# A new plan for a MoBA and retention block: a folded branch A, own steps in plain fp32, one pass of contexts

**Profiler page.** The page is one execution under the profiler, slowest core; times in us unless marked ns, Lnnn a source line. Parts: engine busy times, 40 slices in busy tenths (PEclk is TensorE's granted clock), DMA queues, the critical chain, the costliest instruction groups (busy, mean ns, idle before and its releaser), DMA issues.

```text
span 642.2 us, 7995 instructions; the slowest of 8 cores (623.4 to 642.2 us)
## 1 busy us (share of the span) xinstructions
PE 589.1 (92%) x2748; PEld 480.3 (75%) x2748; DVE 486.0 (76%) x546; ACT 399.0 (62%) x509; POOL 15.1 (2%) x12
## 2 busy tenths in 40 slices
PE   2999969999999999799999789999999989989984
PEld 2678747888888888578888678998999766756643
DVE  4788667765657476969877588888867998979856
ACT  3577455736545463476766656776767956867663
POOL 0000000000000003500000000000000000000000
PEclk9999968888888888799999799999999989979997
DMA  7839997676756669558898367997999999999970
GB/s 232 308 125 296 237 311 252 212 249 192 255 208 210 220 213 315 189 147 279 269 317 305 127 193 226 330 332 234 313 338 345 305 346 334 315 338 326 330 273 34
DMA packets 46600, 166.64 MB, mean 260 GB/s; under 512 B 5424, under 2 KB 5808, under 8 KB 46432
## 3 DMA queue, kind: packets, MB, share of 16 engines
q1 hardware_dynamic: 45968, 163.93, 78.6%
q10 hardware_dynamic: 592, 2.19, 1.2%
HBM read 165.55 MB, written 0.55 MB: 259 GB/s over the span
## 4 chain that ended last, share of the span: by engine, by line
PE 70%; DMA 11%; DVE 7%; ACT 6%; issue 4%; SPq 2%; ACTq 0%; DVEq 0%
PE bank L724 12%; PE bank L725 12%; PE bank L670 11%; PE bank L671 11%; PE bank L672 11%; DMA raw<-in_w_stream 9%; PE bank L808 5%; PE bank L763 4%; ACT slots L886 3%; DVE slots L1088 3%; PE bank L716 2%; DMA in_ctx_raw<-in_w_stream 2%; SPq L648 1%; PE bank L853 1%; PE bank L829 1%
## 5 line engine op out<-in xcount | busy, mean ns | idle before, releaser
L1088 DVE TENSOR_TENSOR slots<-raw,slots 128x1024 fp32r<-128x1024 f32 x224 | 271.1, 1239 | 65.2 <-ACT slots L886 63.9
L886 ACT ACTIVATE slots<-raw 128x1024 fp32r<-128x1024 f32 x224 | 230.3, 1055 | 76.5 <-DMA raw<-in_w_stream 33.0
L670 PE MATMUL bank<-xT_hi,slots 128*128 128x512 f32 x256 | 108.2, 423 | 19.7 <-ACT xT_hi L883 11.8
L724 PE MATMUL bank<-slots,h_st 128*128 128x512 f32 x256 | 109.8, 429 | 5.4 <-DVE slots L1088 3.9
L671 PE MATMUL bank<-xT_lo,slots 128*128 128x512 f32 x256 | 107.0, 418 | 0.0
L725 PE MATMUL bank<-slots,h_st 128*128 128x512 f32 x190 | 79.1, 416 | 0.0
L670 PEld LDWEIGHTS bank<-xT_hi,slots 128*128 128x128 f32 x256 | 53.0, 207 | 34.1 <-issue 21.4
L672 PE MATMUL bank<-xT_hi,slots 128*128 128x512 f32 x176 | 73.1, 415 | 0.0
L1088 DVE TENSOR_TENSOR in_ctx<-in_ctx_raw,slots 128x1024 fp32r<-128x1024 f32 x35 | 41.9, 1220 | 31.2 <-ACT slots L886 31.0
L724 PEld LDWEIGHTS bank<-slots,h_st 128*128 128x128 f32 x256 | 52.3, 204 | 16.3 <-issue 5.5
L886 ACT ACTIVATE slots<-in_ctx_raw 128x1024 fp32r<-128x1024 f32 x35 | 36.6, 1059 | 42.6 <-PE bank L672 25.1
(11 more groups left out here) (194 smaller groups left out, 838.8 us busy)
## 6 DMA issues: line engine op xcount, KB each, us to landing
raw<-in_w_stream SPq DMA_DIRECT2D x235, 512.0 KB, 8.8
in_ctx_raw<-in_w_stream SPq DMA_DIRECT2D x35, 512.0 KB, 6.1
in_q_raw<-in_w_stream SPq DMA_DIRECT2D x22, 512.0 KB, 10.7
raw<-in_x_t SPq DMA_DIRECT2D x7, 512.0 KB, 8.3
raw<-in_x_n SPq DMA_DIRECT2D x5, 512.0 KB, 8.1
in_ctx_raw<-in_x_n SPq DMA_DIRECT2D x3, 512.0 KB, 6.1
table<-bias_row SPq DMA_DIRECT2D x8, 128.0 KB, 7.6
table<-in_c_decay ACTq DMA_DIRECT2D x1, 1024.0 KB, 10.3
```

Of the source, the lines that this page charges most:

```text
L670: pe.matmul(acc, st_hi, mv_hi, start=first, stop=False)
L724: pe.matmul(acc, st[:, 2 * k + kk, :], hi[:, cols], start=k == 0 and kk == 0, stop=False)
L886: act.activation(hi, raw_of(s), COPY).then_inc(hi_ready, 1)
L1088: dve.tensor_tensor(lo, raw_of(s), hi.bitcast(F32), ALU.subtract).then_inc(lo_ready, 1)
```

**Old kernel.**

| | us |
|---|---|
| two runs | 639.37 and 646.46, median 642.91 |
| the profiled execution, its own time | 643.96 |
| its span on the slowest core (core 1) | 642.2 |
| the cores' spans | 623.4 to 642.2 |
| TensorE busy (matmuls) | 589.1 |
| VectorE busy | 486.0 |
| ScalarE busy | 399.0 |
| moved by DMA | 166.64 MB, mean 260 GB/s |

**Task.**

```python
h = rms_norm(x, g_mix)                        # x: 512 x 2048
q_a,k_a,v_a,z_a, q_b,k_b,v_b,z_b, g_a,g_b = split(h @ w_in)   # eight of 1024 columns, two of 2048
# MoBA, 8 heads x 128: scores of a query against its own block of 256 keys (causal) and the
# earlier block, which it sees only if its gate (q @ mean of the block's k) is finite;
# + a T5 bias by distance, softmax, @ v_a
y_a = moba_attention(q_a, k_a, v_a, rel_bias) * silu(z_a)
# retention, 8 heads x 128: rotated q, k; causal scores times gamma**(i-j); @ v_b; RMS norm per head
y_b = retention(q_b, k_b, v_b) * silu(z_b)
x = x + (sigmoid(g_a) * (y_a @ w_a) + sigmoid(g_b) * (y_b @ w_b)) @ w_out
x = x + sigmoid(rms_norm(x, g_ple) @ w_ple_gate) * (p @ w_ple_proj)     # p: 512 x 256
out = rms_norm(x, g_final)
```

**Change tried.**

**Branch A.** Its 16 keys steps go. In their place 16 `fold` steps multiply, for each feature tile and head, the key weights with the queries of the 64 own tokens (16 fp32 matmuls of 64 columns in two halves of the partitions); ScalarE and VectorE copy and split the result, and eight `scores_a` steps take it against x by feature, in three passes per row block (four row blocks of 16 tokens x 8 heads; widths 512, 384, 256, 128). The softmax is then over four row blocks instead of four pairs of heads.

**Own steps.** All 228 stay whole: a block now holds one feature tile times 1024 output columns, and an own step is two fp32 matmuls of 512 columns with the 64 tokens' unsplit features as stationary tile, one for the left 512 columns into partitions 0 to 63, one for the right ones into partitions 64 to 127 (`halves`). There are 18 units, each with one accumulator bank. Gates and z are used where they are, by token; only q_a, q_b, b0, b1, out0 and out1 are turned. `val` steps are eight fp32 matmuls of 128 columns, also in two halves.

**Contexts.** 16, one for each feature tile, both branches in one moving operand (18 matmuls, 7,680 columns); ctx_sb is copied out by ScalarE alone, unsplit.

**The plan.** One class paces the order by a table of lengths (`LONG`, `BLOCK_LONG`): an own step is put in where the DMA's reckoned time is ahead of TensorE's. Only xT, xn and the 16 keys steps of branch B are split.

**The slots.** Nine ring slots, three for high parts, four extra ones, and one on each tile that is not in use at the time (tiles of x, of k_rot and k_swap, queries, h, nat, contexts, gates, ple, z).

**Loads and tables.** SP issues all loads but the store of bias_row. The decay table is made by ScalarE from a tile of distances (256 KB); the bias table is 256 KB instead of 1 MB; x of the own tokens is loaded once, by token.

The diff at its core:

```diff
-UNITS = [("q_a", "h", KT // 2, 2), ("z_a", "h", KT // 2, 2), ("g_a0", "h", KT // 2, 2), ("q_b", "h", KT // 2, 2),
-         ("z_b", "h", KT // 2, 2), ("g_a1", "h", KT // 2, 2), ("g_b0", "h", KT // 2, 2), ("g_b1", "h", KT // 2, 2),
-         ("ple0", "p", 1, 2), ("ple1", "p", 1, 2), ("a0", "y_a", NH // 2, 2), ("a1", "y_a", NH // 2, 2),
-         ("b0", "y_b", NH // 2, 2), ("b1", "y_b", NH // 2, 2)]
-UNITS += [(f"out{c}", "m", KT // 2, 1) for c in range(D // CH)] + [(f"gate{c}", "x1", KT // 2, 1) for c in range(D // CH)]
+UNITS = [("q_b", "h", KT), ("q_a", "h", KT), ("z_b", "h", KT), ("z_a", "h", KT), ("g_b0", "h", KT), ("g_b1", "h", KT),
+         ("g_a0", "h", KT), ("g_a1", "h", KT), ("ple0", "p", 2), ("ple1", "p", 2), ("a0", "y_a", NH), ("a1", "y_a", NH),
+         ("b0", "y_b", NH), ("b1", "y_b", NH), ("out0", "m", KT), ("out1", "m", KT), ("gate0", "x1", KT),
+         ("gate1", "x1", KT)]
 UNIT = {name: i for i, (name, *_) in enumerate(UNITS)}
...
-WHOLE = {"b": (2,), "out": (5,), "gate": (5,)}
...
+RING = 9
+HIS = 3
+CTX_RING = 2
+XN_FIRST = 3
+X_SLOTS, EXTRA_SLOTS = 16, 4
...
+LONG = {"own_turn": 1.5, "own": 0.87, "keys": 5.6, "fold": 1.2, "scores_a": 3.85, "ctx": 3.7, "val": 0.9,
+        "unit_turn": 0.65, "scores_b": 1.0, "turn_b": 0.6, "turn_a": 0.55, "x_rms": 2.0, "y_turn": 0.6}
+DRAWN_OUT, DRAWN_OUT_END = 1.1, 190.0
+BLOCK_LONG = 1.57
+BLOCKS = "own", "keys", "fold", "val", "xT", "xn"
+LEAD = 4.0
+SPLIT_AHEAD = 4
+BLOCK_AHEAD = 3
+SOFT = (0.0, 3.0, 0.8, 2.4), (3.0, 3.0, 0.8, 2.4), (5.6, 2.4, 0.8, 2.0), (7.6, 2.0, 0.8, 2.0)
+KEPT = 6
+RESERVE = 14
...
+    def own_step(self):
+        u, k = self.own.pop(0)
+        self.emit("own", u, k)
+        name, _, steps = UNITS[u]
+        if k == steps - 1:
+            self.hold = True
+            self.emit("unit_out", u)
+            if name[:2] == "q_" or name in ("b0", "b1") or name[:3] == "out":
+                self.chain((1.4, "unit_turn", u), (0.0, "unit_in", u))
+            if name[:4] == "gate":
+                self.job(1.0, "unit_in", u)
+        self.flush()
...
+    def fill(self, most=99, least=0):
+        n = 0
+        while len(self.own) > self.keep and n < most and (n < least or (not self.hold and self.dma + BLOCK_LONG <= self.pe - LEAD)):
+            self.own_step()
+            n += 1
...
+    for c in range(CHUNKS):
+        fold(2 * c)
+        fill(most=2, least=1)
+        fold(2 * c + 1)
+        fill(least=1)
+        if c:
+            scores(c - 1)
+    fill(least=2)
+    scores(CHUNKS - 1)
+    plan.keep = 0
+    for b in range(TT):
+        soft, exp, norm, turn = SOFT[b]
+        plan.chain((soft, "soft", b), (exp, "exp", b), (norm, "norm", b), (turn, "turn_a", b), (0.0, "p_a", b))
+    plan.keep, n = 0, 0
+    while ("p_a", TT - 1) not in plan.entries:
+        plan.own_step()
+        n += 1
+        if n % 3 == 0 and n // 3 <= XN_FIRST:
+            plan.emit("split", "xn", n // 3 - 1)
+    assert n // 3 >= XN_FIRST
+    plan.keep = KEPT
+    for j in range(CHUNKS):
+        if XN_FIRST <= j + XN_FIRST - 1 < CHUNKS:
+            plan.emit("split", "xn", j + XN_FIRST - 1)
+        if j + XN_FIRST < CHUNKS:
+            plan.emit("xn", j + XN_FIRST)
+        context(2 * j)
+        context(2 * j + 1)
+        values += [br * KT + d for d in (2 * j, 2 * j + 1) for br in range(2)]
+        while values:
+            value()
+            fill(most=1)
+    plan.chain((0.1, "y_out", 1), (1.1, "y_turn", 1), (0.0, "y_in", 1))
+    plan.chain((1.2, "y_out", 0), (5.0, "y_turn", 0), (0.0, "y_in", 0))
+    while plan.own:
+        plan.own_step()
+    while ("y_in", 1) not in plan.entries:
+        plan.pe += 0.1
...
+            def halves(acc, st, left, right, first, last):
+                pe.matmul(acc[0:OWN, :], st, left, start=first, stop=last)
+                return pe.matmul(acc[OWN:P, :], st, right, start=first, stop=last)
...
-                acc = bank[ACC_BANK[group]][:, :]
-                if is_whole(STREAM[s]):
-                    raw_wait(pe, s)
-                    whole = {"y_b": y_sb, "m": merged, "x1": x1_g}[operand]
-                    for kk in range(2):
-                        mm = pe.matmul(acc[0:OWN, :], whole[:, 2 * k + kk, :], raw_of(s)[:, kk * CH:(kk + 1) * CH],
-                                       start=False, stop=False)
-                    mm.then_inc(step_done, 1)
-                    return
-                weights_ready(s)
-                hi, lo = parts_of(s)
-                for kk in range(2):
-                    cols = slice(kk * CH, (kk + 1) * CH)
-                    pe.matmul(acc, st[:, 2 * k + kk, :], hi[:, cols], start=k == 0 and kk == 0, stop=False)
-                    mm = pe.matmul(acc, st[:, 2 * k + kk, :], lo[:, cols], start=False,
-                                   stop=k == steps - 1 and kk == 1)
-                mm.then_inc(step_done, 1)
-            def keys_step(s, w, br, half, k):
-                weights_ready(s)
-                hi, lo = parts_of(s)
...
+                raw_wait(pe, s)
+                st = {"h": h, "p": p_sb, "y_a": y_a, "y_b": y_b, "m": m_f, "x1": x1_f}[operand]
+                halves(acc_of(u), st[:, k, :], raw_of(s)[:, 0:CH], raw_of(s)[:, CH:], k == 0, k == steps - 1
+                       ).then_inc(step_done, 1)
...
+            def fold_step(s, ft):
+                acc = fold_banks[ft % 2]
+                if ft == 0:
+                    pe.wait_ge(q_a_ready, 1)
+                    pe.wait_ge(*emptied["z_a"])
+                elif ft == 1:
+                    pe.wait_ge(q_rotated, 1)
+                else:
+                    pe.wait_ge(qk_lo_ready, ft - 1)
+                raw_wait(pe, s)
+                part = raw_of(s).rearrange("p (h w f) -> p h w f", h=NH, w=2)
+                for head in range(NH):
+                    for w in range(2):
+                        mm = pe.matmul(acc[w * OWN:(w + 1) * OWN, head * OWN:(head + 1) * OWN], part[:, head, w, :],
+                                       q_a[:, head, :], start=head == 0, stop=head == NH - 1)
+                mm.then_inc(step_done, 1)
...
+                for f in range(2):
+                    ft = 2 * c + f
+                    hi, lo = tiles(qk_hi[:, c % 2, f, :]), tiles(qk_lo[:, c % 2, f, :])
+                    for b in range(TT):
+                        w = WIDTH[b]
+                        mm = passes(moba[b], hi[:, b, :], lo[:, b, :], xT_hi[:, ft, 0:w], xT_lo[:, ft, 0:w],
+                                    ft == 0 and b < 3, ft == KT - 1 and b != 1)
+                mm.then_inc(scores_a_done, 1)
...
+                for half, acc in enumerate(context_bank(d)):
+                    tiles_seen = TT - 2 * half
+                    for kt in range(tiles_seen):
+                        first = 2 * half * P
+                        n = min(2 * P, WIDTH[kt] - first)
+                        seen = slice(SEEN[kt] + first, SEEN[kt] + first + n)
+                        hi, lo = (t[:, :, seen].rearrange("p w (b n) -> p b w n", n=P) for t in (w_hi, w_lo))
+                        mm = passes(acc[:, 0:2 * n], xn_hi[:, d, kt, :], xn_lo[:, d, kt, :], hi, lo,
+                                    kt == 0, kt == tiles_seen - 1)
+                    mm.then_inc(ctx_done, 1)
...
+                for i in range(PAIRS):
+                    for w in range(2):
+                        head = 2 * i + w
+                        mm = pe.matmul(acc[w * OWN:(w + 1) * OWN, i * P:(i + 1) * P], part[:, head * OWN:(head + 1) * OWN],
+                                       raw_of(s)[:, head * DH:(head + 1) * DH], start=d == 0 and i == 0,
+                                       stop=d == KT - 1 and i == PAIRS - 1)
```

More of the change, by code:

```diff
@@ new lines, in queue_order @@
+def queue_order(plan):
+    order = []
+    for e in plan:
+        if e[0] in BLOCKS or e[0] == "load":
+            at, passed = len(order), 0
+            while e[0] in ("xT", "keys") and at and order[at - 1][0] == "own" and passed < BLOCK_AHEAD:
+                at, passed = at - 1, passed + 1
+            order.insert(at, e)
+    return order
+PLAN = make_plan()
+QUEUE = queue_order(PLAN)
+STREAM = [e for e in PLAN if e[0] in BLOCKS]
+WEIGHTS = [e for e in STREAM if e[0] not in ("xT", "xn")]
@@ L311, in share_slots @@
-    return lands, splits, ahead, max(s for s, (slot, _) in enumerate(lands) if CTX_SLOT <= slot < Q_SLOT)
-LANDS, SPLITS, AHEAD, LAST_IN_CTX = share_slots()
-PARTED = np.cumsum([not is_whole(e) for e in STREAM]).tolist()
+            lands[s] = fits[0]
+    splits_left = 2 * CHUNKS
+    for i, e in enumerate(PLAN):
+        free = [place for place in free if until.get(place[0], i) >= i]
+        give()
+        if e[0] == "split" and S_OF[e[1:]] not in lands:
+            raise ValueError(f"{e} comes before a slot for its block")
+        if e[0] == "split" and e[1] == "keys":
+            highs[S_OF[e[1:]]] = high.pop(0)
+            splits_left -= 1
+        if e[0] in ("own", "fold", "val", "keys"):
```

(39 more changed lines are left out.)

1829 lines of the change are left out of this document (888 added, 941 removed).

**Predicted.** A long part bound by TensorE with DMA partly idle, then a tail at full DMA rate. Contexts' end at 420 us, plus 94 for remaining blocks and 10 for the end: 524 us span, 525 forecast; range 500 to 562.

**Effect.** The edit saved 19.6% of the run time.

The changed kernel is faster: the ratio of its time to the time before is 0.8036, with a 95% interval of 0.7982 to 0.8089. Its undisturbed executions took 516.3 to 517.6 us; a chip's second state, in which some cores show a lower granted clock and which befell a good part of the executions of this kernel, brings the median of all eleven up to 530.24 us. The profiled execution took 517.27 us, its span is 515.5 us, and the eight cores lie within 3 us of each other (512.6 to 515.5), where before they were 19 us apart.

A forecast was written before the change was run, and what follows sets the result against it.

The forecast's parts named there:

- T: Time when TensorE leaves the contexts: 442 us summed, 414 if folds pair and drains cost nothing; 420 taken.
- DMA alone: Whole kernel bound by DMA traffic: 164.5 MB, 497 us at 331 GB/s, plus start 1 and end 10, 508 us.
- (e): 228 own steps, two 64-column fp32 matmuls on different array halves: 0.93 us each if overlapped, 212 us; otherwise 1.86, 424 us.
- (1): Rival on own steps: halves run one after another, 1.86 us a step, 762 us in all; chance 0.10.
- (2): Rival on own steps: halves overlap in part, 1.3 us a step, 616 us in all; chance 0.06.
- The formula behind them: With p per own step: T = 420 + 164 x (p - 0.93), end T + larger of 94 and 96 p, + 10.
- two remarks on p: Own-step price p: the end passes 642 us at 1.40; at 1.4 no gain, at 1.5 it is 668.
- Fold: 16 branch A steps of 16 fp32 matmuls on TensorE: 2.1 us each taken, 34 in all; 1.1 if halves run together.
- The low clock: TensorE before the contexts' end: 174 us at 0.8 stay under the same density, costing 35 us.
- Both together: At T at most 37 of 96 tail blocks landed; 94 us and 10 follow, T + 104: 524 us of span.
- rival (3): DMA binds at a lower rate with all eight cores pulling: 300 GB/s, 560 us; chance 0.09.
- (4): Case for the whole kernel: DMA alone bounds and slots suffice, 505 to 512 us; part of the forecast's lower end.

The follow-up runs named there:

- serial runs: Changed kernel, both own-step matmuls writing partitions 0 to 63: in 192 of 228 own steps 635.0 us, ratio 1.0003; only in 80 tail steps 563.8 us, ratio 0.903.
- half-load run: Changed kernel with every own block loaded by half and both matmuls reading that half, 104.7 MB instead of 164.4: 476.6 us, ratio 0.7534.
- fp32r runs: Half-loaded own blocks as in the half-load run, with the 96 own steps of the first six units as four full-width fp32r matmuls: span 475.9 us.
- run with own steps first: Changed kernel with LEAD -1000.0 instead of 4.0, own steps going in as early as the order allows: 567.1 us, ratio 0.9087.

**Why the prediction came true, and where it did not.**

**The time.** Forecast 525, with 524 of span; measured 517.3, with 515.5 of span. The sign, the mechanism (overlapping halves, then DMA as bound) and the range held; several steps missed. That they hardly show in the time is partly luck: the contexts' end T was 28 us too late, but by the forecast's own sum DMA alone needs 508 us, and every T below 404 gives that.

**The price on which all hung, (e).** Complete overlap, as forecast: 0.855 us a step against 0.93; an unbroken step of two matmuls one after the other is 1.71 us in the serial runs, so the 1.86 of the earlier trace rows holds the change of shape besides. Rivals (1) and (2) fall. The formula behind them was too steep: for the serial run (112 changed steps before T, 80 behind) it gives T = 420 + 96 = 516 and an end of 516 + 150 + 10 = 676 us, where 465 and 635 were measured, since its T = 420 held 35 us of low clock that did not come, and the true T of 392 held waits for DMA that the added work fills. The two remarks on p, 1.40 as the break-even above all, stand too low for the same reason.

**Fold.** 2.1 us taken, 1.0 measured (221.5 to 280.5 us holds all 16, one is 0.93 to 1.08 us). The lower end, in pairs, was right: 17 us too many. The halving to 2.1 did not follow from its row either: loads of 136 ns for 205 would have made 2.8 of 4.2. Changes of shape: about 0.1 us each way against 0.16 assumed. Contexts 3.56 (3.4 forecast), scores_a 3.99 (3.7), values 0.91 (0.93).

**The low clock.** This step failed. I kept 35 us at 0.8 "under the same density". The clock was 0.99, and it was 1.00 at a higher density in the half-load run, so density was the wrong reason. What was gone with the change is the splits' load, and added load brings the low clock back; but six cores of the kernel before kept their clock under the very same splits, so that the splits alone cost TensorE these 35 us is not shown. One profiled execution was taken for the rule: on the chip where the kernel before had no low clock in any of seven executions its median is 628 us, and from there to 517.3 it is still 111 us, so most of the gain has another source.

**T, the contexts' end.** 420 forecast, 392 measured, and 376 where DMA is out of the way. The estimate is 44 us above 376; 16 us of waits for DMA, which it did not hold, bring the measured T nearer to it. The low end, 414, was added up wrongly: 17 us for fold and 16 for the changes of shape off 442 give 409.

**Both together.** I wanted DMA idle for 15 us in the middle, share 0.85, and SP's waits under 60 us. All three missed: share 0.99 to 1.00, waits 181 us. With T at 392 the slots suffice. "DMA alone", forecast at 508, is what binds: 164.43 MB / 0.330 = 498, 4.7 us lost in the first 20 (252 instead of 330 GB/s), 8.8 us from the last own step's start at 506.69 to the end make 512; the rest is spread over shares of 0.99. The rival (3), a lower rate with all eight cores pulling, falls: 329 to 330 GB/s on each of the eight cores from 20 to 500 us. Nearest to the 515.5 us that came is the case I had called (4), 505 to 512. The first reading of the earlier trace rows was loose too: the digit of DMA is 9 from the 29th slice on, so its share is full from about 450 us, not only in the last fifth; no term of the sum used it.

**The splits as cover.** ScalarE and VectorE under 200 us each: 122.1 and 116.3. **The end.** 10 us forecast, 8.8 measured.

**What to carry to other kernels.**

Before pricing a low clock, look at it on every core and in more than one execution: here the same kernel with the same work had a stretch of about 160 us at 0.81 on some pairs of cores and not on others. Work on a hidden engine is not always free: added work on ScalarE and VectorE brought that level on all eight cores and, with the delays that it caused, made the span 38 us longer (553.9 for 515.5). Two matmuls of 64 stationary columns belong into different halves of the output partitions; without it in 192 of 228 steps the kernel is 119 us slower, the whole gain. And where DMA is to be the bound, reckon the span as the time at full share plus every microsecond in which DMA is idle (within 1 us in one run, 7 in another), and choose order and slots by that; bytes saved where the slots are full come back as idle time.

**What the runs showed of the hardware that I had not expected.**

- Eight cores with TensorE busy without a gap keep a granted clock of 1.00 (half-load and fp32r runs); with ScalarE and VectorE loaded beside it the spacing of the same matmuls goes from 0.428 to 0.525 us.
- The level of 0.81 comes to the two cores of a pair (0 and 1, 2 and 3, and so on) together. Drops to 0.50 within it apart, it lasts 159 to 164 us on most pairs and 211 to 306 on some under added load. It can outlast the load, and it can end while the load is higher than before.
- All eight cores can draw 329 to 330 GB/s each at once for 480 us.
- Two fp32 matmuls on the two column halves start 0.01 us apart and cost what one costs; going over to the full width and back costs about 0.1 us each way.
- The TensorE clock also falls when DMA starves it: to 0.50 behind waits such as the one of 3.43 us in the run with own steps first, which gives the means of 0.91 and 0.90 in its windows, where TensorE was busy for 77 and 82 of 100 us.
